# Flexible engine choice for norm, copy and gMLP steps, fixed weight slots, piecewise x store, and gate groups first, in one trunk layer on 8 cores

## The diff under test

- `flex` tasks carry several (engine, instruction) ways. The first of these engines that the model finds free takes the task: squares (ACT, POOL or DVE), the norm's multiplication (DVE or POOL), its scale and shift (ACT or DVE), the copies of q, k and gates (ACT or DVE), the gMLP's normalisation (ACT or DVE), add and multiplication (DVE or POOL).
- The norm multiplies x by the reciprocal root first, and applies scale and shift together afterwards.
- `slot_plan` gives each weight slice a fixed slot. From u on the slots are u0: 0, gv0: 1, gv1: 2, u1: 0, ab: 0, 1, 2, 0, wo: 1, 2. The slices before keep their index modulo 3, in the new order.
- x is stored in 8 pieces for each tile, each waiting for its own piece of x.
- `qfb` moves out of x's area (with `zsb` cut from 4 to 3 buffers), and 8 gate units come ahead of the first head's projections, on banks 0 to 3.

```diff
         return len(self.sems) - 1
+
+    def cost_of(self, eng, fn):
+        p = Probe()
+        fn(p)
+        return (p.cost * (1.5 if eng == "pool" else 1.0), p.tab)
+
+    def flex(self, ways, deps=()):
+        t = Task(None, 0)
+        t.ways = [(e, fn) + self.cost_of(e, fn) for e, fn in ways]
+        t.subs.append((None, [d for d in deps if d is not None]))
+        return self._close(t)
 
...
         link = [0.0]
+
+        def put(t):
+            for e in ([t.eng] if t.ways is None else [w[0] for w in t.ways]):
+                pend[e].append(t)
         for t in self.tasks:
...
             if t.left == 0:
-                pend[t.eng].append(t)
+                put(t)
         out = []
...
             t = pick[1]
-            pend[e].remove(t)
+            if t.ways is None:
+                pend[e].remove(t)
+            else:
+                for w in t.ways:
+                    pend[w[0]].remove(t)
+                    if w[0] == e:
+                        t.eng, fn, t.cost, t.tab = w
+                t.subs = [(fn, t.subs[0][1])]
             c = t.cost
...
         nxt += 1
-    for i in range(4):
-        if i == 0:
-            order += [("att", 0), ("att", 1), ("gate", 0)]
-        else:
-            order += [("att", 2 * i), ("att", 2 * i + 1), ("gate", i)]
+    order += [("att", 0), ("gate", 0), ("att", 1), ("att", 2), ("gate", 1), ("att", 3), ("att", 4), ("gate", 2), ("att", 5),
+              ("att", 6), ("gate", 3), ("att", 7)]
     order += [("u", 0), ("gv", 0), ("gv", 1), ("u", 1)]
...
     return order
+
+def slot_plan(plan):
+    slots = {}
+    n = 0
+    for key in plan:
+        if key == ("u", 0):
+            n = 0
+        slots[key] = n % NSLOT
+        if key[0] in ("u", "gv"):
+            slots[key] = {("u", 0): 0, ("gv", 0): 1, ("gv", 1): 2, ("u", 1): 0}[key]
+        elif key[0] == "ab":
+            slots[key] = (0, 1, 2, 0)[key[1]]
+        elif key[0] == "wo":
+            slots[key] = (1, 2)[key[1]]
+        elif key[0] == "ffn2":
+            slots[key] = key[1] % NSLOT
+        n += 1
+    return slots
 
...
         wsem = [B.new_sem("wslot") for _ in range(NSLOT)]
+        sl = slot_plan(plan)
+        holder = [None] * NSLOT
         W = {"next": 0, "load": {}, "rel": {}}
...
                 j = W["next"]
-                assert j < NSLOT or (j - NSLOT) in W["rel"], (j, plan[j])
-                deps = W["rel"].get(j - NSLOT, []) if j >= NSLOT else []
+                k = sl[plan[j]]
+                assert holder[k] is None or holder[k] in W["rel"], (j, plan[j])
+                deps = [] if holder[k] is None else W["rel"][holder[k]]
+                holder[k] = j
                 if j == 0:
...
                 n = slice_size(plan[j][0])
-                W["load"][j] = B.dma("pool", slots[j % NSLOT][:, 0:n], wb_d[:, offs[j]:offs[j] + n],
-                                     wsem[j % NSLOT], deps)
+                W["load"][j] = B.dma("pool", slots[k][:, 0:n], wb_d[:, offs[j]:offs[j] + n],
+                                     wsem[k], deps)
                 W["next"] += 1
...
             w_ensure(i)
-            for j in range(i + 1, i + NSLOT):
-                if j - NSLOT < 0 or (j - NSLOT) in W["rel"]:
-                    w_ensure(j)
-                else:
+            while W["next"] < min(len(plan), i + NSLOT):
+                h_ = holder[sl[plan[W["next"]]]]
+                if h_ is not None and h_ not in W["rel"]:
                     break
-            return slots[i % NSLOT], W["load"][i]
+                w_ensure(W["next"])
+            return slots[sl[key]], W["load"][i]
 
...
 
-        def make_norm(sh, sc1p, statbank, off, nrs=2, nsq=2, init=()):
+        def make_norm(sh, sc1p, statbank, off, nrs=2, nsq=2, init=(), ntmp=2):
             save = po[0]
...
             lb = palloc(F32, TB)
-            tmp = Rot([palloc(F32, TB) for _ in range(2)], init)
+            tmp = Rot([palloc(F32, TB) for _ in range(ntmp)], init)
             rs = Rot([palloc(F32, TB) for _ in range(nrs)], init)
...
                         i, ap, deps = sq.next()
-                        ta = B.op("act", lambda e, ap=ap, c=c, tsl=tsl: e.activation(ap[:], xT[:, c, tsl], AF.Square),
-                                  deps=deps + xdeps)
+                        ta = B.flex([
+                            ("act", lambda e, ap=ap, c=c, tsl=tsl: e.activation(ap[:], xT[:, c, tsl], AF.Square)),
+                            ("pool", lambda e, ap=ap, c=c, tsl=tsl: e.tensor_tensor(ap[:], xT[:, c, tsl], xT[:, c, tsl], ALU.mult)),
+                            ("dve", lambda e, ap=ap, c=c, tsl=tsl: e.tensor_tensor(ap[:], xT[:, c, tsl], xT[:, c, tsl], ALU.mult))],
+                                  deps=deps + (xdeps if len(xdeps) < 8 else [xdeps[c]]))
                         sq.wrote(i, ta)
...
                         i, ap, deps = sq.next()
-                        ta = B.op("act", lambda e, ap=ap, c=c, tsl=tsl: e.activation(ap[:], xT[:, c, tsl], AF.Square),
+                        ta = B.flex([
+                            ("act", lambda e, ap=ap, c=c, tsl=tsl: e.activation(ap[:], xT[:, c, tsl], AF.Square)),
+                            ("pool", lambda e, ap=ap, c=c, tsl=tsl: e.tensor_tensor(ap[:], xT[:, c, tsl], xT[:, c, tsl], ALU.mult)),
+                            ("dve", lambda e, ap=ap, c=c, tsl=tsl: e.tensor_tensor(ap[:], xT[:, c, tsl], xT[:, c, tsl], ALU.mult))],
                                   deps=deps + xdeps)
...
                     j, tap, deps = tmp.next()
-                    td = B.op("dve", lambda e, tap=tap, rap=rap, c=c, tsl=tsl: e.scalar_tensor_tensor(
-                        tap[:], xT[:, c, tsl], sc1p[:, c:c + 1], rap[:], ALU.mult, ALU.mult),
-                        deps=deps + [tr] + xdeps + moddeps)
+                    td = B.flex([
+                        ("dve", lambda e, tap=tap, rap=rap, c=c, tsl=tsl: e.tensor_tensor(tap[:], xT[:, c, tsl], rap[:], ALU.mult)),
+                        ("pool", lambda e, tap=tap, rap=rap, c=c, tsl=tsl: e.tensor_tensor(tap[:], xT[:, c, tsl], rap[:], ALU.mult))],
+                        deps=deps + [tr] + xdeps)
                     tmp.wrote(j, td)
...
                         log.append(td)
-                    th.append(B.op("act", lambda e, tap=tap, c=c, tsl=tsl: e.activation(hT[:, c, tsl], tap[:], AF.Identity, bias=sh[:, c:c + 1]),
-                                   deps=[td] + hwar + moddeps))
+                    th.append(B.flex([
+                        ("act", lambda e, tap=tap, c=c, tsl=tsl: e.activation(
+                            hT[:, c, tsl], tap[:], AF.Identity, bias=sh[:, c:c + 1], scale=sc1p[:, c:c + 1])),
+                        ("dve", lambda e, tap=tap, c=c, tsl=tsl: e.tensor_scalar(
+                            hT[:, c, tsl], tap[:], sc1p[:, c:c + 1], sh[:, c:c + 1], ALU.mult, ALU.add))],
+                        deps=[td] + hwar + moddeps))
                     tmp.read(j, th[-1])
...
         h_tok0 = [nb0(T, [x_tok[T], t_const], mod_tok[0], [], phase="apply", info=st0[T]) for T in range(NT)]
-        nb1 = make_norm(modT[:, 24:32], der[:, 16:24], ada_bank[0], U_OFF, nsq=8)
+        nb1 = make_norm(modT[:, 24:32], der[:, 16:24], ada_bank[0], U_OFF, nsq=8, ntmp=2)
         h_tok1 = [None] * NT
...
         def epi1(T, xtoks, hrd):
-            xs_tok.append(B.dma("sp", xs_d[T].rearrange("p (c t) -> p c t", c=8), xT[:, :, T * TB:(T + 1) * TB], s_xs[T], deps=xtoks))
+            for c in range(8):
+                xs_tok.append(B.dma("sp", xs_d[T][:, c * TB:(c + 1) * TB], xT[:, c, T * TB:(T + 1) * TB], s_xs[T], deps=[xtoks[c]]))
             flush1()
...
         Eb = Rot([palloc(BF16, 1024) for _ in range(4)], x_dead)
-        qfb = Rot([palloc(F32, TB) for _ in range(3)], x_dead)
         sqb = Rot([palloc(F32, TB) for _ in range(2)], x_dead)
...
         po[0] = U_OFF + 18432
-        zsb = Rot([palloc(F32, TB) for _ in range(4)])
+        zsb = Rot([palloc(F32, TB) for _ in range(3)])
+        qfb = Rot([palloc(F32, TB) for _ in range(3)])
         assert po[0] <= ARENA - 4096
...
                 fi, qf, fdeps = qfb.next()
-                tf = B.op("act", lambda e, pb=pb, qf=qf: e.activation(qf[:], psum[:, pb, :], AF.Identity), deps=[tp] + fdeps)
+                tf = B.flex([("act", lambda e, pb=pb, qf=qf: e.activation(qf[:], psum[:, pb, :], AF.Identity)),
+                             ("dve", lambda e, pb=pb, qf=qf: e.tensor_copy(qf[:], psum[:, pb, :]))], deps=[tp] + fdeps)
                 bank_rd[pb].append(tf)
...
             zi, zs, zdeps = zsb.next()
-            tc = B.op("dve", lambda e, zs=zs, pb=pb: e.tensor_copy(zs[:], psum[:, pb, :]), deps=[tp] + zdeps)
+            tc = B.flex([("dve", lambda e, zs=zs, pb=pb: e.tensor_copy(zs[:], psum[:, pb, :])),
+                         ("act", lambda e, zs=zs, pb=pb: e.activation(zs[:], psum[:, pb, :], AF.Identity))], deps=[tp] + zdeps)
             bank_rd[pb].append(tc)
...
             z_tok[(c, T)] = td
```

(30 more changed lines are left out.)

## What the kernel has to compute

```python
# b, s, d = 8, 2048, 1024; D_FF = 2816; 8 heads of 2x64, values of 128; gMLP width 1024, chunks of 128
h = modulate(rmsnorm(x), sh0, sc0)                 # h * (1 + scale) + shift
x = x + 0.5 * g0[:, None, :] * swiglu(h, w_ffn1_gate[l], w_ffn1_up[l], w_ffn1_down[l])

h = modulate(rmsnorm(x), sh1, sc1)
proj = h @ w_in[l]                                 # q, k, v, u, gv, gates
gu = jax.nn.gelu(proj[..., COL_U:COL_GV], approximate=False)
gv = jax.nn.gelu(proj[..., COL_GV:COL_GATE], approximate=False)
gates = jax.nn.sigmoid(proj[..., COL_GATE:].astype(jnp.float32)).astype(x.dtype)
gates = gates.reshape(b, s, N_BRANCHES, d)
y_a = diff_attention(q, k, v, rel_bias_table, q_norm_g[l], k_norm_g[l], lam,
                     lam_init, subln_g[l]) @ w_a_proj[l]
y_b = spatial_gating(gu, gv, gmlp_ln_g[l], gmlp_ln_b[l], w_spatial[l],
                     b_spatial[l]) @ w_b_proj[l]   # u * (w_s @ layernorm(gv) + b_s), by chunk
merged = gates[:, :, 0] * y_a + gates[:, :, 1] * y_b
x = x + g1[:, None, :] * (merged @ w_o[l])

h = modulate(rmsnorm(x), sh2, sc2)
x = x + 0.5 * g2[:, None, :] * swiglu(h, w_ffn2_gate[l], w_ffn2_up[l], w_ffn2_down[l])
```

## Baseline

| | before |
|---|---|
| median of 3 runs | 2011.44 us (2010.51 to 2012.56) |
| profiled execution | 2010.96 us, span 2009.3 us |
| busy PE / DVE / ACT / POOL | 1827.6 / 1138.8 / 733.7 / 332.8 us |
| chain that ended last | PE 81%, DMA 6%, ACT 4%, issue 3%, DVE 3% |

### Profiler output for the unedited kernel

The page is one execution under the profiler, slowest core; times in us unless marked ns, Lnnn a source line. Parts: engine busy times, 40 slices in busy tenths (PEclk is TensorE's granted clock), DMA queues, the critical chain, the costliest instruction groups (busy, mean ns, idle before and its releaser), DMA issues.

```text
span 2009.3 us, 35770 instructions; the slowest of 8 cores (1996.2 to 2009.3 us)
## 1 busy us (share of the span) xinstructions
PE 1827.6 (91%) x12580; PEld 963.4 (48%) x12580; DVE 1138.8 (57%) x2066; ACT 733.7 (37%) x1201; POOL 332.8 (17%) x418
## 2 busy tenths in 40 slices
PE   3379999999977999999999999969996999999998
PEld 0134444444436766766766654434342444444443
DVE  0265666666674555555555532586445766666666
ACT  4321111111174565655566668832317111111110
POOL 0000000000004444444355420340000000000000
PEclk9989999999988999999999999979997999999999
DMA  9730343333463113103103225129851111122105
GB/s 231 126 67 1 68 79 65 53 53 58 78 186 85 38 44 69 48 29 65 52 30 65 59 59 127 22 53 169 219 147 32 32 32 32 32 56 40 32 1 168
DMA packets 47518, 145.80 MB, mean 73 GB/s; under 512 B 5192, under 2 KB 6384, under 8 KB 40432
## 3 DMA queue, kind: packets, MB, share of 16 engines
q0 software_dynamic: 8928, 74.45, 21.2%
q1 hardware_dynamic: 38416, 69.05, 11.4%
HBM read 184.37 MB, written 33.56 MB: 108 GB/s over the span
## 4 chain that ended last, share of the span: by engine, by line
PE 81%; DMA 6%; ACT 4%; issue 3%; DVE 3%; SPq 1%; POOL 1%; DVEq 0%; ACTq 0%; POOLq 0%
PE psum L525 69%; PE psum L1054 6%; PE psum L1003 4%; DMA arena<-wblob 2%; SPq L180 1%; DMA xspill<-arena 1%; DMA arena<-zgate 1%; DMA arena<-xT 1%; POOL arena L1290 1%; PE psum L919 1%; DVE arena L659 1%; ACT arena L1016 1%; ACT arena L666 1%; PE psum L1101 0%; DVE arena L730 0%
## 5 line engine op out<-in xcount | busy, mean ns | idle before, releaser
L525 PE MATMUL psum<-arena 128*128 128x512 bf16 (+4 forms) x8868 | 1586.7, 337 | 152.7 <-DMA arena<-wblob 32.9
L525 PEld LDWEIGHTS psum<-arena 128*128 128x128 bf16 (+1 forms) x8868 | 776.4, 99 | 933.5 <-issue 244.7
L730 DVE SCALAR_TENSOR_TENSOR arena<-psum,arena 128x512 f32<-128x512 f32 x704 | 479.8, 743 | 3.6 <-PE psum L525 3.3
L706 ACT ACTIVATE arena<-psum 128x512 f32<-128x512 f32 x176 | 104.9, 597 | 775.3 <-PE psum L525 456.0
L1016 ACT ACTIVATE arena<-psum 128x1024 bf16<-128x1024 f32 (+1 forms) x288 | 273.2, 974 | 134.0 <-PE psum L1003 99.9
L709 DVE TENSOR_TENSOR arena<-arena,psum 128x512 bf16<-128x512 f32 x176 | 120.9, 688 | 337.1 <-PE psum L525 333.6
L180 POOL DMA_DIRECT2D arena<-wblob x62 | 33.8, 545 | 1129.6 <-PE psum L525 1121.9
L1054 PE MATMUL psum<-arena 128*128 128x129 bf16 x2176 | 169.9, 220 | 3.8 <-DVE arena L1073 2.3
L1054 PEld LDWEIGHTS psum<-arena 128*128 128x128 bf16 x2176 | 133.8, 97 | 39.4 <-issue 28.7
L1003 PE MATMUL psum<-arena 64*128 64x256 bf16 (+1 forms) x1152 | 105.5, 268 | 16.9 <-ACT arena L1086 8.2
L1029 DVE TENSOR_TENSOR arena<-arena 128x256 bf16<-128x256 bf16 (+1 forms) x184 | 74.8, 431 | 37.4 <-ACT arena L1016 28.8
(11 more groups left out here) (75 smaller groups left out, 746.3 us busy)
## 6 DMA issues: line engine op xcount, KB each, us to landing
arena<-wblob POOLq DMA_DIRECT2D x22, 1536.0 KB, 13.0
arena<-wblob POOLq DMA_DIRECT2D x32, 1024.0 KB, 10.9
zgate<-arena SPq DMA_DIRECT2D x64, 256.0 KB, 2.4
arena<-zgate SPq DMA_DIRECT2D x64, 256.0 KB, 14.3
arena<-xT SPq DMA_DIRECT2D x4, 2048.0 KB, 27.1
xspill<-arena SPq DMA_DIRECT2D x4, 2048.0 KB, 9.0
arena<-xspill SPq DMA_DIRECT2D x8, 1024.0 KB, 18.3
outT<-arena SPq DMA_DIRECT2D x32, 256.0 KB, 2.9
```

Source lines behind the costliest of these rows:

```text
L525: e.matmul(out_ap, l, r, start=s0, stop=s1),
L706: ta = B.op("act", lambda e, sap=sap, gb=gb: e.activation(sap[:], psum[:, gb, :], AF.Silu), deps=sdeps + [tg])
L730: tx = B.op("dve", lambda e, d=d, db=db, tsl=tsl: e.scalar_tensor_tensor(xT[:, d, tsl], psum[:, db, :], hg[:, d:d + 1], xT[:, d, tsl], ALU ...
```

## On the chip

Run time stayed within half a per cent, down by 0.27%.

The changed kernel takes 2005.68 us (median), against 2010.97 us for the kernel before over all their runs: a ratio of 0.9973, with a 95% interval of 0.9961 to 0.9984. By the ratio that is 5.4 us faster.

The account below looks back on a forecast made before the run. TensorE was taken to bound the kernel, so only its idle and slow stretches could be won: 2011.4 - 17 (handover) - 8 (norms) - 9 (gMLP) + 8 (u slice) = 1985.4, say 1985 us, range 1966 to 2003.

Parts of the forecast that it names:

- the handover to the mixer: First FFN to mixer, TensorE busy 37.83 of 60 us: of 22 us idle and some 6 lost to clock, 17 back.
- the two other norms: Norm ahead of the second FFN, 6 us, and first norm, 2 us, from spreading squares and scaling over three engines.
- the end of the gMLP: 11.2 of 20 us idle: first projection's matmuls fill the hole, the add may leave GpSimd; 9 us won.
- a first u slice whose weights come late: After attention: u0 takes the last gate slice's slot, released about 1185 us, load lands after 14.2 us; 8 us charged.
- its slow case: u load stalls TensorE its full 14 us, GpSimd and VectorE slow each other, holes stay: about 2018 us; slower 0.06.
- The store of 25.39 us: At the handover, mixer's first buffers wait for x's undivided store; piece by piece, most is out perhaps 8 us earlier.
- the hole: TensorE's idle stretch between first FFN and mixer, some 22 of 60 us, blamed on the wait for x's store.
- the eight gate units: Units of 1.73 us, 13.8 us together, said to move from attention into the hole at the handover.

## Review

### Why the prediction was right or wrong

The prediction said 1985 us; the kernel took 2005.7 us. It was right that the change makes the kernel faster, and wrong by 20 us in how much. The sum was 17 us for the handover to the mixer (the stretch between the first FFN and attention), 8 us for the two other norms, 9 us for the end of the gMLP, less 8 us for a first u slice whose weights come late.

**The main cause: GpSimd's share of the norms.** The prediction took a third engine for spare capacity, because GpSimd was idle there, and priced its steps as if VectorE ran on unharmed. That the two slow each other stood in its slow case (about 2018 us), but the sum had no term for it. With GpSimd alone taken out of the norms' choices, the kernel takes 1995.0 us, 0.9916 of the time before against 0.9973: the choice of GpSimd costs 11.5 of the 20 us. VectorE's multiplications, which read two tiles of SBUF, take 1243 ns on average when a GpSimd instruction overlaps them and 689 ns when none does; the scale and shift, with one tile, takes 1000 against 556 ns. One multiplication took 4.76 us, through four GpSimd instructions in a row. The trace agrees with the Trainium skill, page "SBUF — State Buffer", section "Who interferes with whom": a VectorE instruction with two SBUF inputs contends with a GpSimd instruction that reads SBUF. The additions that drain TensorE's results stand behind these instructions on VectorE, so TensorE waits too, 3.80 us behind that one. Without GpSimd the first FFN ended 4.9 us sooner and the stretch through the last norm and FFN was 7.1 us shorter. The mixer norm's last step came 9.5 us sooner as well (609.7 against 619.2 us), but there the store of x took its place, and attention ended 3.8 us later after the first FFN. Two things are not told apart: how much is VectorE being held, and how much GpSimd's own multiplication, which takes 1288 ns even when no such instruction of VectorE overlaps it, where VectorE takes 689.

**The step that failed most: "of the 22 us idle and some 6 us lost to the clock I expect 17 us back".** From the first FFN's last silu to the end of attention the change won 4.8 us, and 1.5 us where only placement was changed (625.6 to 624.1). The store of 25.39 us went off the chain only because the norm had become slower. The prediction said that, stored piece by piece, most of x would be out earlier, and put 8 us on it. In the kernel before, the undivided store landed at 616.0 us (median of the cores). With the engines of before and the rest of the change kept, the last piece landed at 613.9 us, and with GpSimd out of the norms at 617.8 us: a piece of 256 KB then took 26.73 us beside three weight loads, with the DMA engines busy throughout (a share of 1.01 from 595 to 618 us, after 0.29 from 570 to 590), and it was again the last wait of the first q and k step, on all 8 cores. Dividing the store took little or nothing off its end. Besides, the hole has other layers before the store. In the kernel before, VectorE and ScalarE were full (10.00 of 10 us each between 580 and 590 us) with the FFN's last additions and the norm; and the norm's last step, at 609.5 us, also ends the reading of x, so that even without any store its area comes free only 6.5 us sooner. And the eight gate units did not fall into the hole. TensorE in the kernel after (start us, us, line, operands; the gate units lie in the piece of 110):

```profile
602.14 4.41 PE L567 MATMUL psum<-arena 128*128 128x512 bf16 x40 [1.49 <-ACT arena L692]
611.91 5.01 PE L567 MATMUL psum<-arena 128*128 128x256 bf16 x32 [5.37 <-DVE arena L708]
624.34 5.61 PE L567 MATMUL psum<-arena 128*128 128x128 bf16 x48 [7.42 <-ACT arena L948]
...
630.78 17.51 PE L567 MATMUL psum<-arena 128*128 128x256 bf16 x110 [0.61 <-ACT arena L958]
...
648.44 0.34 PE L1059 MATMUL psum<-arena 64*128 64x256 bf16 x4
```

Attention's first score matmul comes at 648.44 us, behind the gates. The copies of all eight gate units lie between 634.5 and 647.3 us, behind the hole. With every choice of engine put back, TensorE is back at 603 to 611 us, and the gates still come behind (the piece of 80):

```profile
603.09 5.96 PE L567 MATMUL psum<-arena 128*128 128x256 bf16 x32 [0.88 <-DVE arena L640]
611.03 5.32 PE L567 MATMUL psum<-arena 128*128 128x128 bf16 x48 [1.99 <-ACT arena L942]
617.20 15.72 PE L567 MATMUL psum<-arena 128*128 128x256 bf16 x80 [0.84 <-ACT arena L942]
632.75 0.61 PE L967 MATMUL psum<-arena 128*128 128x128 bf16 x8
```

Why they come so late is open: TensorE's order is fixed ahead of time by the cost model, and no run varied it. Their 13.8 us were moved, not hidden: with the engines of before, the stretch from the norm's end to the first score matmul grew by 9.8 us (17.1 to 26.9), and attention shrank by 10.5 us (566.7 to 556.2).

**The norms, 8 us.** The last norm gave 3.7 us (476.8 to 473.1), and the start lost 2.5 us where 2 were to be won. Without GpSimd the last norm gives 10.8 us (466.0). The mechanism, sharing the steps with engines that have time, was right for ScalarE and VectorE, and wrong for GpSimd.

**The gMLP, 9 us, and the u slice, 8 us.** Both were right in kind: gv took 11.6 us less (102.4 to 90.8), and its first step came 11.9 us later after attention (27.0 to 38.9). Neither counts for much. From attention's end to the end of the gated projections the kernel takes 260.5 us before and 262.3 us after, and between 262.1 and 263.2 us in five variants whose parts differ by up to 6.5 us, most likely because that stage is held by its loads: the DMA engines are 0.83 to 0.96 busy, and one load took 12.05 us to be issued by SyncE. No run moved these loads, so this is argued, not shown. And one variant speaks against it: the changed kernel with only two weight slots exchanged, so that the u slice comes sooner, showed 256.6 us, while its attention ended 4.2 us later, and its ratio (0.9968) does not differ from the change's own; why is open.

**What the sum left out.** The free choice between ScalarE and VectorE for the copies of q, k and gates shortens attention by 6.6 us (556.2 to 549.6), and with these copies alone free the time goes from 0.9994 to 0.9965. The prediction had no term for it. It hides part of the shortfall: placement alone gives nothing that can be measured (0.9994, 0.9980 to 1.0009). Nor had it a term for the output projection, whose stretch became 2.5 us shorter (57.0 to 54.5 us), with placement alone too.

So the 5.4 us are, by the ratios: about 1 us for placement (not clear of zero), 6 us for the copies, about 4 us more with the gMLP's choice (from two times, and not clear of zero), some 6 us for norm steps shared by ScalarE and VectorE (the two times with the norms alone put back, about 0.9945, against 0.9916), less 11.5 us for GpSimd in the norms.

### What to carry to other kernels

An idle engine is spare capacity only if it shares nothing with the busy one: before steps go to GpSimd, look in a trace whether VectorE's instructions of that stretch get longer when GpSimd's overlap them (here those with two SBUF tiles and the scale and shift with one, but not those that read PSUM), and whether anything that TensorE waits for stands behind them. When a transfer is taken off the chain at a stage border, find what ends next there, and next after that, since a hole is as short as its last layer. A transfer cut into pieces is not out earlier if its last piece shares the DMA engines with other loads: look at when the last piece lands. And work that is placed ahead to fill a hole has to be able to run at that time, or it only changes places.

### What was not expected of the hardware

A VectorE instruction that reads two SBUF tiles can be held through several GpSimd instructions in a row, not only through one: 4.76 us for one that takes 0.69 us. By the Trainium skill, page "SBUF — State Buffer", section "SBUF: two separate sides", the loser blocks for the whole instruction of the other; here it was four, on every core. In the gMLP the bf16 multiplication of two SBUF tiles shows the same in both kernels: before the change 128 of its 256 instructions were overlapped by GpSimd and took 1430 ns on average, the others 676 ns; after it, of those left on VectorE, 128 of 136 were overlapped and took 1643 ns. The Trainium skill, page "Perfetto Trace Analysis", section "Optimizing Scalar/DVE Operations", warns that moving work between these two might not help; in these norms it cost 11.5 us.
